# Two-layer hybrid decoder trunk on one core: mLSTM chunks normalised inside the next chunk, a two-pass gate unit, and four changed orders

## Chip, cores and metric

The kernel runs on one core of one Trainium2 chip. The metric is the device time of one launch in microseconds (us), taken as the median of several runs. Matmuls run on TensorE (PE in the profile), elementwise work on VectorE (DVE) and ScalarE (ACT), weight splitting on GpSimd (POOL), and the weight loads are issued by SyncE (SP).

## The reference, cut to what matters

Two layers, then a final RMSNorm. Each layer reads 1024 tokens of width 1024:

```python
h = rmsnorm(x, norm_mix)
z = h @ w_in          # rq rk rv rg | pu | mq mk mv mo | mi mf (4 + 4 gate columns)
y_ret  = retention(rq, rk, rv, rg, positions, ret_gn)     # rotary q and k, chunks of 128
y_pool = pool_mix(pu, pool_w, pool_scale)                 # windows 2, 4, 8, 16, then a linear map
y_ml   = mlstm(mq, mk, mv, mo, mi, mf, ...)               # 8 chunks of 128 tokens, 4 heads of 96
x = x + concat(y_ret, y_pool, y_ml) @ w_out
x = x + (silu(gate) * up) @ w_down                        # SwiGLU, d_ff 2816
x = x + sigmoid(rmsnorm(x, norm_ple) @ w_ple_gate) * (p_i @ w_ple_proj)
```

In `mlstm` each chunk's output `num / den` goes through `head_norm`: the mean over the 96 channels of a head is taken off, and the rest is multiplied by `rsqrt(var + eps)`. The result is multiplied by a gain and by `sigmoid(o)`. All is in float32.

## The kernel before, in words

**Numbers in two parts.** To keep float32 accuracy at the speed of the reduced float type (fp32r), every operand of the large products is split into a high part (`w_hi`, `h_hi`, made by ScalarE's Copy) and the remainder (`w_lo` by GpSimd, `h_lo` by VectorE). `three_passes` then issues three matmuls for each 128x128 weight tile and half of 512 tokens: hi by hi, lo by hi, hi by lo.

**Units and halves.** The columns of `w_in` are cut into 27 units of 128 columns: unit 0 (`U_GATES`) holds the 8 mLSTM gate columns and zeros beside them, then q, k, v and o of the mLSTM, the retention gate, the two pooling units and nine retention units (q, k, v for each of three head pairs). A unit is two halves (512 tokens each) of 8 tiles by 3 matmuls, written to one of four PSUM banks of `proj`. Weights pass a ring of three slots: ScalarE makes the high part (`units_high`), GpSimd the low part (`split`), always two units ahead. VectorE's `evacuate` takes each half out of PSUM.

**One written order.** `macro_schedule` returns a list (`MACRO`) of steps. Every engine walks the same list and does its own part of each step, so a step's place in the list sets its place in every engine's queue; semaphores join them. For each mLSTM chunk n the list has `ml_a` (transposes and the scores on TensorE; decay and mask on VectorE and ScalarE), one half of a unit, `ml_b` (numerator, carried state, and the chunk's division, mean and variance on VectorE) and the other half. After the last chunk's `ml_a`, for which no half is left, `ml_b` follows directly. `gate_funcs` then takes three sigmoids and three silus on ScalarE and, after them, one `Sqrt` over the variances of all eight chunks; `ml_norm` takes the reciprocal and multiplies the eight chunks; `ml_fin` transposes 24 blocks of 128x128 into the four `aux` banks and applies gate and gain; `pool_sums` makes the windows' sums on VectorE, `pool` the pooling products. The retention passes follow, again with one half of a unit between their steps.

**The start.** In layer 0 the first two units run as `x` arrives, tile by tile (`first_units`): VectorE makes eight low parts (L612), then seven sums of squares (L619). After tile 7 of unit 0 TensorE runs the token sums (`sums`, L2046), which wait for the last of those seven. GpSimd splits the weights of unit 2 once the last low part is made (`first_lo`).

**The layer boundary.** Layer 1's gate unit waits tile by tile for the next layer's `h_lo` (L568). Unit 2's high part is made after the token root on ScalarE.

**The last FFN block.** `ffn_blocks` on ScalarE, in the last of 20 blocks: step i copies, makes high parts of operands and of the next units, loads the stored activations (`load_pair`) and, in steps 2 to 5, makes two activation high parts each (`act_high`), the pair before having to be loaded.

**The end.** VectorE adds the last two squares to a running sum (`gate_square(L, 14)` and `(L, 15)`), TensorE sums over partitions, ScalarE takes the root, VectorE scales the second half of the output.

## Time and profile before

| | |
|---|---|
| median of 3 runs | 2525.93 us (2525.21 to 2527.05) |
| the profiled execution, its own time | 2527.18 us |
| its span, first to last instruction | 2525.1 us |
| TensorE busy | 2485.7 us, 98% of the span |
| TensorE idle while it waited, by name | 28.8 us in 7 groups |
| VectorE, ScalarE, GpSimd busy | 1238.0, 853.7, 992.1 us |
| mean granted TensorE clock | 0.994 of full speed |

The profiled execution lies 1.25 us above the median, and 2.1 us of its time lie outside its span. A matmul's end is modelled in the profile, and matmuls overlap there, so distances between their starts say more than their durations.

### The profile page before, as it was taken

How to read it: one execution, taken by the hardware profiler on the slowest of the kernel's cores; microseconds unless marked ns; L12 is line 12 of the kernel's file. 1: busy time of each engine (PE TensorE's matmuls, PEld its weight loads, DVE VectorE, ACT ScalarE, POOL GpSimd, SP SyncE). 2: the span in 40 equal slices, each digit the busy share in tenths (PEclk: the TensorE clock that was granted, in tenths of full speed). 3: DMA queues.
4: the chain of work that ended last, by engine and by line, in shares of the span. 5: the costliest groups of instructions: out<-in, count | busy, mean ns of one | idle time of the engine just before them, and what ended most of it. 6: DMA issues, size and time to landing. Idle time of an engine off the chain costs nothing.

```text
span 2525.1 us, 29697 instructions
## 1 busy us (share of the span) xinstructions
PE 2485.7 (98%) x11844; PEld 2052.7 (81%) x11844; DVE 1238.0 (49%) x1746; ACT 853.7 (34%) x1237; POOL 992.1 (39%) x596
## 2 busy tenths in 40 slices
PE   7999999999999999999999999999999999999997
PEld 5888788888888878888888888888888888888885
DVE  7856756454333352332585667546443333423335
ACT  4221225433333341234333121334333333322253
POOL 3211112177788742212121111222877887222220
PEclk9999999999999999999999999999999999999998
DMA  4322223122322252311142112311223223422111
GB/s 157 93 67 51 71 63 109 34 92 76 96 79 76 82 202 80 104 50 50 42 145 80 51 47 67 101 60 66 76 76 95 80 76 101 164 104 73 51 50 67
DMA packets 62904, 208.64 MB, mean 83 GB/s; under 512 B 8872, under 2 KB 17320, under 8 KB 58416
## 3 DMA queue, kind: packets, MB, share of 16 engines
q1 hardware_dynamic: 34848, 120.60, 15.2%
q10 hardware_dynamic: 27920, 86.16, 9.9%
q8 instruction: 94, 1.54, 0.2%
q14 instruction: 42, 0.34, 0.0%
HBM read 161.08 MB, written 32.54 MB: 77 GB/s over the span
## 4 chain that ended last, share of the span: by engine, by line
PE 97%; DVE 1%; ACT 1%; DMA 1%; issue 0%; POOL 0%; ACTq 0%; DVEq 0%; POOLq 0%
PE proj L1908 20%; PE proj L1910 20%; PE proj L1909 20%; PE proj L2002 5%; PE proj L2004 5%; PE proj L2003 5%; PE aux L2002 5%; PE aux L2004 5%; PE aux L2003 5%; PE aux L2046 1%; PE aux L2146 1%; PE aux L2137 1%; PE aux L2127 0%; PE aux L2232 0%; PE aux L2237 0%
## 5 line engine op out<-in xcount | busy, mean ns | idle before, releaser
L1859 POOL TENSOR_TENSOR w_lo<-w_raw,w_hi 128x1024 fp32r<-128x1024 f32 (+1 forms) x145 | 366.9, 2531 | 1312.2 <-ACT w_hi L1440 1312.0
L1908 PE MATMUL proj<-h_hi,w_hi 128*128 128x512 f32 x1792 | 711.9, 397 | 12.8 <-DVE h_lo L612 12.8
L1909 PE MATMUL proj<-h_hi,w_lo 128*128 128x512 f32 x1792 | 700.5, 391 | 0.0
L1910 PE MATMUL proj<-h_lo,w_hi 128*128 128x512 f32 x1792 | 700.4, 391 | 0.0
L1908 PEld LDWEIGHTS proj<-h_hi,w_hi 128*128 128x128 f32 x1792 | 338.2, 189 | 86.8 <-issue 16.5
L1909 PEld LDWEIGHTS proj<-h_hi,w_lo 128*128 128x128 f32 x1792 | 338.4, 189 | 71.8 <-issue 3.4
L1910 PEld LDWEIGHTS proj<-h_lo,w_hi 128*128 128x128 f32 x1792 | 338.1, 189 | 71.0
L1440 ACT ACTIVATE w_hi<-w_raw 128x1024 fp32r<-128x1024 f32 (+1 forms) x143 | 147.0, 1030 | 448.2 <-PE proj L1910 340.3
L1001 DVE TENSOR_TENSOR x<-x,proj 128x512 f32<-128x512 f32 x128 | 87.7, 687 | 407.3 <-PE proj L1910 407.1
L1866 POOL TENSOR_TENSOR w_lo<-w_raw,w_hi 128x512 fp32r<-128x512 f32 x120 | 183.6, 1531 | 88.5 <-ACT w_hi L1426 88.5
L1866 POOL TENSOR_TENSOR w_lo<-turns,w_hi 128x512 fp32r<-128x512 f32 x120 | 180.4, 1504 | 62.9 <-ACT w_hi L1426 62.9
L1908 PE MATMUL proj<-ffn_b,w_hi 128*128 128x512 f32 x320 | 124.7, 390 | 1.8 <-POOL w_lo L1859 1.8
L1910 PE MATMUL proj<-ffn_b,w_hi 128*128 128x512 f32 x320 | 124.6, 389 | 0.0
L2002 PE MATMUL proj<-h_hi,w_hi 128*128 128x512 f32 x320 | 124.6, 389 | 0.0
L2003 PE MATMUL aux<-h_hi,w_lo 128*128 128x512 f32 x320 | 124.5, 389 | 0.0
L2004 PE MATMUL aux<-h_lo,w_hi 128*128 128x512 f32 x320 | 124.5, 389 | 0.0
L1909 PE MATMUL proj<-ffn_b,w_lo 128*128 128x512 f32 x320 | 124.5, 389 | 0.0
L2004 PE MATMUL proj<-h_lo,w_hi 128*128 128x512 f32 x320 | 124.5, 389 | 0.0
L2002 PE MATMUL aux<-h_hi,w_hi 128*128 128x512 f32 x320 | 124.5, 389 | 0.0
L2003 PE MATMUL proj<-h_hi,w_lo 128*128 128x512 f32 x320 | 124.5, 389 | 0.0
L1426 ACT ACTIVATE w_hi<-turns 128x512 fp32r<-128x512 f32 x120 | 75.5, 629 | 139.5 <-PE proj L2004 98.6
L1426 ACT ACTIVATE w_hi<-w_raw 128x512 fp32r<-128x512 f32 x120 | 75.0, 628 | 140.6 <-PE aux L2004 93.0
(280 smaller groups left out, 4052.1 us busy)
## 6 DMA issues: line engine op xcount, KB each, us to landing
w_raw<-weights SPq DMA_DIRECT2D x170, 512.0 KB, 3.7
act_spill<-act ACTq DMA_DIRECT2D x44, 512.0 KB, 5.5
turns<-weights SPq DMA_DIRECT2D x40, 512.0 KB, 4.3
h_whole<-act_spill ACTq DMA_DIRECT2D x12, 1024.0 KB, 8.5
ffn_b_whole<-act_spill ACTq DMA_DIRECT2D x8, 1024.0 KB, 5.8
w_raw<-weights SPq DMA_DIRECT2D x16, 384.0 KB, 3.1
rows<-ret_qkv ACTq DMA_DIRECT2D x40, 128.0 KB, 2.3
x<-x_in ACTq DMA_DIRECT2D x8, 512.0 KB, 8.5
```

The costliest lines, as they stand in the source:

```text
L1001: v.tensor_tensor(x[:, m, hs(h)], x[:, m, hs(h)], pbank(u, k), ALU.add).then_inc(emptied[bank(u, k)].sem, 1)
L1426: a.activation(operand_slot(L, b, i)[0], block_weights(L, b)[i], ACT.Copy).then_inc(operand_hi.sem, 1)
L1440: a.activation(whi[:, slot, 0:n], raws[raw_slot][:, 0:n], ACT.Copy).then_inc(unit_hi.sem, 1)
L1859: g.tensor_tensor(wlo[:, slot, 0:n], w, whi[:, slot, 0:n].bitcast(F32), ALU.subtract).then_inc(weights_ready.sem, 1)
L1866: g.tensor_tensor(lo, block_weights(L, b)[i], hi.bitcast(F32), ALU.subtract).then_inc(operand_ready.sem, 1)
L1908: pe.matmul(out, wh, rhi, start=first, stop=False)
L1909: pe.matmul(out, wl, rhi, start=False, stop=False)
L1910: return pe.matmul(out, wh, rlo, start=False, stop=final)
L2002: pe.matmul(out, wh[:, o], hi, start=first and j == 0, stop=False, skip_group_check=True)
L2003: pe.matmul(out, wl[:, o], hi, start=False, stop=False, skip_group_check=True)
L2004: ins = pe.matmul(out, wh[:, o], lo, start=False, stop=j == 3, skip_group_check=True)
L2046: pe.matmul(abank(name), mean_all, acc[:, h, :], start=True, stop=True).then_inc(aux_done.sem, 1)
```

## The change

Six things change.

1. **mLSTM normalisation.** The root of each chunk's variance is taken by ScalarE in the next chunk's `ml_a`, as `Ln` and `Exp(-0.5 x)` (`ml_root`), and the multiplication by it stands at the end of the next chunk's `ml_b`. Only the last chunk's is left after the loop. The single `Sqrt` and the reciprocal go.
2. **Halves around the last chunk.** The two halves of the first retention unit stand around the last `ml_b`, as in the other chunks; the later units move up by as much. `ml_fin` is cut in two: 12 transposes for each half of the tokens, in three banks, with a unit's half between.
3. **Orders before the first retention pass.** The first pair's units come as k, q, v (`ret_unit`); the pooling sums are cut in four parts on VectorE (`pool_sum`), two of them inside the first retention pass, and the pooling products stand before `ret_y` of that pass. The buffers change with them: the sums use `rows`, and the exchange of k's and q's halves goes to others.
4. **The gate unit in two passes.** Its 64 low columns are written into the empty columns 64 to 127 of the high tile (`gate_low` on GpSimd, half as many elements), so one stationary tile gives both: `two_passes` multiplies it by `h_hi` and by `h_lo`. `evacuate` takes both halves of the partitions, and one add on VectorE joins them.
5. **Waits and orders.** GpSimd's split of unit 2 at the start waits for the last sum of squares (`first_sum`). In the last FFN block the high parts 2 and 3 move from step 3 to step 4 and all of 2 to 5 stand there.
6. **The end.** The last two squares are not added on VectorE; TensorE takes them as two more matmuls into the same bank.

```diff
     for n in range(NCH):
-        m.append(("ml_a", n))
-        if n < NCH - 1:
-            m.append(("half", U_MO + n + 1, 0))
-        m.append(("ml_b", n))
-        if n < NCH - 1:
-            m.append(("half", U_MO + n + 1, 1))
-    m += [("gate_funcs",), ("ml_norm",), ("unit", U_RET), ("ml_fin",), ("pool_sums",), ("unit", U_RET + 1),
-          ("unit", U_RET + 2), ("pool",)]
-    m += [("rope_k", 0), ("rope_add", 0), ("rope_q", 0)]
+        u = U_MO + n + 1 if n < NCH - 1 else U_RET
+        m += [("ml_a", n), ("half", u, 0), ("ml_b", n), ("half", u, 1)]
+    m += [("gate_funcs",), ("ml_fin", 0), ("ml_norm",), ("half", U_RET + 1, 0), ("ml_fin", 1), ("half", U_RET + 1, 1),
+          ("rope_k", 0), ("rope_add", 0), ("half", U_RET + 2, 0), ("pool_sum", 0, 0), ("pool_sum", 0, 1),
+          ("half", U_RET + 2, 1), ("rope_q", 0)]
     for p in range(PAIRS - 1):
         for i, step in enumerate(("", "turn", "scores", "state", "ret_y", "spread")):
             if step == "spread":
                 m.append(("rope_add", p + 1))
+            if p == 0 and step == "ret_y":
+                m.append(("pool",))
             m.append((step, p))
+            if p == 0 and step in ("turn", "scores"):
+                m.append(("pool_sum", 1, ("turn", "scores").index(step)))
...
-    "ml_fin": lambda *a: [(("yt", j, h), (2 * j + h) % 4) for j in range(MC) for h in range(2)],
+    "ml_fin": lambda h: [(("yt", j, h), (j + 3 * h) % 4) for j in range(MC)],
...
                 if u == U_GATES:
-                    src, scale, dst = src[0:64], scale[0:64], mix[0:64, 0, sl]
+                    v.tensor_tensor(mix[0:64, 0, sl], src[0:64], scale[0:64], ALU.mult).then_inc(vec_step.sem, 1)
+                    step_at(L)
+                    src, scale, dst = src[64:128], scale[64:128], mix[0:64, 2, sl]
...
+                v.tensor_tensor(mix[0:64, 0, :], mix[0:64, 0, :], mix[0:64, 2, :], ALU.add).then_inc(vec_step.sem, 1)
+                v.wait_ge(vec_step.sem, step_at(L))
...
                 v.wait_ge(vec_step.sem, step_at(L, ("ml_var", n)))
-
-            def ml_norm(L):
-                v.wait_ge(ml_rt.sem, ml_rt.at(L, 1))
-                v.reciprocal(stat[:, :, :], stat[:, :, :]).then_inc(vec_step.sem, 1)
-                v.wait_ge(vec_step.sem, step_at(L))
-                for n in range(NCH):
-                    hx = vm[:, n, :].rearrange("p (h d) -> p h d", h=MH)
...
+                if n > 0:
+                    ml_norm(L, n - 1)
+
+            def ml_norm(L, n):
+
+                v.wait_ge(ml_rt.sem, ml_rt.at(L, n + 1))
+                hx = vm[:, n, :].rearrange("p (h d) -> p h d", h=MH)
+                v.tensor_tensor(hx, hx, stat[:, n, :].unsqueeze(2).to_broadcast([P, MH, MD]),
+                                ALU.mult).then_inc(vec_step.sem, 1)
+                count(("ml_y", n))
...
                     result_part(0, range(5, 6))
                     gate_out(L, 15)
-                    gate_square(L, 14)
-                    gate_square(L, 15)
...
-                        if last and 2 <= i <= 5:
-                            act_high(L, 2 * i - 4)
-                            act_high(L, 2 * i - 3)
+                        if last:
+                            for f in {2: (0, 1), 4: (2, 3, 4, 5), 5: (6, 7)}.get(i, ()):
+                                act_high(L, f)
...
+            def ml_root(L, n):
+
+                a.wait_ge(vec_step.sem, mark_at(L, ("ml_var", n)))
+                a.activation(stat[:, n, :], stat[:, n, :], ACT.Ln, bias=eps_c, scale=1.0 / MD).then_inc(ml_log.sem, 1)
+                a.wait_ge(ml_log.sem, ml_log.at(L, n + 1))
+                a.activation(stat[:, n, :], stat[:, n, :], ACT.Exp, scale=-0.5).then_inc(ml_rt.sem, 1)
...
+                        if n > 0:
+                            ml_root(L, n - 1)
...
+                            if i == 2:
+                                ml_root(L, NCH - 1)
-
-                        a.wait_ge(vec_step.sem, mark_at(L, ("ml_var", NCH - 1)))
-                        a.activation(stat[:, :, :], stat[:, :, :], ACT.Sqrt, bias=eps_c,
-                                     scale=1.0 / MD).then_inc(ml_rt.sem, 1)
...
+            def gate_low(hi, whole):
+
+                hi3 = hi.rearrange("p (k c) -> p k c", c=P)
+                whole3 = whole.rearrange("p (k c) -> p k c", c=P)
+                return g.tensor_tensor(hi3[:, :, 64:128], whole3[:, :, 0:64], hi3[:, :, 0:64].bitcast(F32), ALU.subtract)
...
                     if u == RING - 1:
-                        g.wait_ge(first_lo, KC)
+                        g.wait_ge(first_sum, KC - 1)
...
+            def two_passes(out, slot, col, rhi, rlo, first, final):
+
+                both = whi[:, slot, col:col + P]
+                pe.matmul(out, both, rhi, start=first, stop=False)
+                return pe.matmul(out, both, rlo, start=False, stop=final)
...
-            sums(DEPTH, -16, 0, (1,))
+            last_row = ("row", 0, 1)
+            pe.wait_ge(sq_added.sem, sq_added.at(DEPTH, -2))
+            pe.wait_ge(aux_read(last_row), aux_free_at(DEPTH, last_row))
+            pe.matmul(abank(last_row), mean_all, acc[:, 1, :], start=True, stop=False)
+            for j in (14, 15):
+                pe.wait_ge(sq_made.sem, sq_made.at(DEPTH, j - 15))
+                ins = pe.matmul(abank(last_row), mean_all, sqr[:, j % 2, :], start=False, stop=j == 15)
+            ins.then_inc(aux_done.sem, 1)
```

How the written order moves TensorE's work at the last chunk of layer 0: first before the change (the first transposes and scores of chunk 7, its two product groups, then the first retention unit, later the 24 transposes of `ml_fin`, whose input is `ml_v`; the projection rows between are left out).

```order
L1910 MATMUL proj<-h_lo,w_hi 128x512
L2118 MATMUL aux<-const,ml_qk 128x96 x4
L2122 MATMUL aux<-const,ml_v 128x128 x3
L2127 MATMUL aux<-ml_qk 128x128 x4
L2137 MATMUL aux<-ml_vx,ml_s 128x97 x4
L2146 MATMUL aux<-ml_c,ml_qk 128x97 x4
L1908 MATMUL proj<-h_hi,w_hi 128x512
...
L2163 MATMUL aux<-const,ml_v 128x128 x24
```

And the same place after the change, where 24 projection matmuls (one half of a unit) stand at each line of dots.

```order
L2164 MATMUL aux<-ml_qk 128x128 x4
L1937 MATMUL proj<-h_hi,w_hi 128x512
...
L2174 MATMUL aux<-ml_vx,ml_s 128x97 x4
L2183 MATMUL aux<-ml_c,ml_qk 128x97 x4
L1937 MATMUL proj<-h_hi,w_hi 128x512
...
L2200 MATMUL aux<-const,ml_v 128x128 x12
...
L2200 MATMUL aux<-const,ml_v 128x128 x12
```

The products that read `ml_s` now come one half later than the scores from which `ml_s` is made, and the transposes are in two groups.

ScalarE in chunk 1 of layer 0, before the change: copy of `ml_vx`, Exp of the decay `ml_d`, four loads of the next decay rows, the next unit's high part.

```order
L1662 ACTIVATE ml_vx<-aux 128x4x96
L1665 ACTIVATE ml_d<-ml_d 128x512
L1670 DMA ml_d<-rows_spill 128x128 x4
L1440 ACTIVATE w_hi<-w_raw 128x1024
L1662 ACTIVATE ml_vx<-aux 128x4x96
```

The same chunk after the change, where `stat` holds the variances.

```order
L1677 ACTIVATE ml_vx<-aux 128x4x96
L1680 ACTIVATE ml_d<-ml_d 128x512
L1685 DMA ml_d<-rows_spill 128x128 x4
L1583 ACT_TABLE_LOAD
L1583 ACTIVATE stat<-stat,small 128x4
L1585 ACT_TABLE_LOAD
L1585 ACTIVATE stat<-stat 128x4
L1448 ACTIVATE w_hi<-w_raw 128x1024
```

Four instructions stand between the decay loads and the high part, two of them loads of a function table, in each chunk.

## Rows read from the trace of the kernel before

**Rows 1.** The page, busy time: engine, us, share of span, instructions.

```profile
PE 2485.7 (98%) x11844; PEld 2052.7 (81%) x11844; DVE 1238.0 (49%) x1746; ACT 853.7 (34%) x1237; POOL 992.1 (39%) x596
```

**Rows 2.** Waits of TensorE: line, waited for, us in total, times, longest.

```profile
PE aux L2137 <- DVE ml_s L788: 4.5, 2, 2.3
PE aux L2046 <- DVE square_sum L586: 4.3, 1, 4.3
PE aux L2046 <- issue: 4.1, 1, 4.1
PE proj L1908 <- POOL w_lo L1859: 1.8, 1, 1.8
PE aux L2163 <- DVE ml_v L842: 0.9, 1, 0.9
PE aux L2163 <- DVE mix L853: 0.4, 1, 0.4
```

**Rows 3.** Timeline of TensorE, steady projection: start, us, what.

```profile
20.21 0.39 PE L1910 MATMUL proj<-h_lo,w_hi 128*128 128x512 f32 x1
...
30.41 0.39 PE L1910 MATMUL proj<-h_lo,w_hi 128*128 128x512 f32 x1
```

**Rows 4.** Line L619 on VectorE at the start: ns min/median/max, first and last start.

```profile
L619 DVE TENSOR_TENSOR square_sum<-square_sum,mix x6: 1224/1226/3236, 24.1 to 34.2; 128x1024 f32<-128x1024 f32 x6
```

**Rows 5.** Timeline of GpSimd at the start, the split of unit 2.

```profile
22.96 2.75 POOL L1853 TENSOR_TENSOR w_hi<-w_raw,zero 128x1024 fp32r<-128x1024 f32 x1 [8.41 <-DVE h_lo L612]
25.78 3.26 POOL L1859 TENSOR_TENSOR w_lo<-w_raw,w_hi 128x1024 fp32r<-128x1024 f32 x1
```

**Rows 6.** Timeline of TensorE, chunks 6 and 7 of layer 0.

```profile
235.59 1.06 PE L2127 MATMUL aux<-ml_qk 96*128 96x128 f32 x8
...
243.72 0.84 PE L2153 MATMUL aux<-ml_vx,ml_kw 128*96 128x97 f32 x8
...
249.92 0.49 PE L2118 MATMUL aux<-const,ml_qk 96*128 96x96 f32 x4
...
250.59 1.06 PE L2127 MATMUL aux<-ml_qk 96*128 96x128 f32 x8
...
268.34 0.60 PE L2163 MATMUL aux<-const,ml_v 128*128 128x128 f32 x4
```

**Rows 7.** Timeline of TensorE, chunk 7 of layer 1 and the transposes.

```profile
1494.16 1.06 PE L2127 MATMUL aux<-ml_qk 96*128 96x128 f32 x8
...
1513.52 3.10 PE L2163 MATMUL aux<-const,ml_v 128*128 128x128 f32 x24
```

**Rows 8.** Windows: stretch, length, busy of PE, PEld, DVE, ACT, POOL, granted clock.

```profile
303.60:348.50 44.90, 44.90 (x301) 36.46 (x300) 23.33 (x38) 11.43 (x15) 7.17 (x3) 1.00 0.23 63
1485.00:1505.00 20.00, 17.73 (x94) 15.41 (x93) 13.12 (x32) 9.84 (x11) 2.35 (x1) 0.83 0.12 35
```

**Rows 9.** Timeline of VectorE, chunk 7 of layer 0, first and last of `ml_b`.

```profile
256.03 0.56 DVE L795 TENSOR_TENSOR ml_tmp<-aux,ml_cols 128x388 f32<-128x388 f32 x1 [2.17 <-PE aux L2146]
...
260.41 0.55 DVE L833 TENSOR_REDUCE stat<-ml_tmp 128x4 f32<-128x384 f32 x1
```

**Rows 10.** Timelines of ScalarE and GpSimd, last FFN block of layer 0.

```profile
908.79 2.01 ACT L1479 ACTIVATE ffn_b<-ffn_b_whole 128x1024 fp32r<-128x1024 f32 x2 [2.19 <-DMA ffn_b_whole<-act_spill]
...
911.92 2.93 POOL L1859 TENSOR_TENSOR w_lo<-w_raw,w_hi 128x1024 fp32r<-128x1024 f32 x1 [5.12 <-ACT w_hi L1440]
```

**Rows 11.** Timelines of VectorE and GpSimd at the layer boundary.

```profile
1274.62 5.39 DVE L568 SCALAR_TENSOR_TENSOR h_lo<-x,early,h_hi 128x512 fp32r<-128x512 f32 x8
...
1285.04 4.75 POOL L1859 TENSOR_TENSOR w_lo<-w_raw,w_hi 128x1024 fp32r<-128x1024 f32 x2 [18.06 <-ACT w_hi L1440]
...
1289.12 0.69 DVE L672 TENSOR_TENSOR conv_raw<-proj,rstd 128x512 f32<-128x512 f32 x1 [3.12 <-PE proj L1910]
```

**Rows 12.** Timeline of ScalarE at the end.

```profile
2511.72 1.28 ACT L1353 ACT_TABLE_LOAD   x1
2514.60 0.69 ACT L1353 ACTIVATE rstd<-aux,small 128x512 f32<-128x512 f32 x1 [1.60 <-PE aux L2046]
```

More of the change, by code:

```diff
@@ L230, with ret_unit @@
 ROW_OF = {key: t for t, (key, _) in enumerate(LOADS)}
+def ret_unit(p, w):
+    return U_RET + 3 * p + ((1, 0, 2)[w] if p == 0 else w)
 def ring_slot(L, u):
@@ L280, in build @@
         r_cos, r_swap = rows[:, 0, :], rows[:, 1, :]
+        pool_t = rows
         small = sb("small", [P, 64])
@@ L670, in evacuate @@
                     p, w = divmod(u - U_RET, 3)
+                    if p == 0:
+                        w = (1, 0, 2)[w]
                     dst = rqkv[:, p % 2, w, sl]
@@ L895, in turn_parts @@
             def turn_parts(L, p, which, to, other):
-                u = U_RET + 3 * p + which
+                u = ret_unit(p, which)
                 v.wait_ge(emptied[bank(u, 0)].sem, emptied_at(L, u, 0))
@@ L910, in turn_add, with k_parts, rope_add, rope_q @@
                     v.wait_ge(vec_step.sem, step_at(L, ("roped", p, which, h)))
+            def k_parts(p):
+                return (r_cos, r_swap) if p > 0 else (T0[:, :], QX[:, :])
             def rope_k(L, p):
-                if p == 0:
+                turn_parts(L, p, 1, *k_parts(p))
+            def rope_add(L, p):
+                if p > 0:
+                    v.wait_ge(aux_done.sem, aux_at(L, ("rv", p - 1, 1)))
+                turn_add(L, p, 1, KR, *k_parts(p))
+            def rope_q(L, p):
+                if p > 0:
+                    v.wait_ge(vec_step.sem, mark_at(L, ("q_xi", p - 1)))
+                else:
                     v.wait_ge(trig_spread, 64)
@@ L917, in rope_k @@
                         v.wait_ge(turns_back, 16)
-                turn_parts(L, p, 1, r_cos, r_swap)
-            def rope_add(L, p):
-                if p > 0:
-                    v.wait_ge(aux_done.sem, aux_at(L, ("rv", p - 1, 1)))
-                turn_add(L, p, 1, KR, r_cos, r_swap)
-            def rope_q(L, p):
-                if p > 0:
-                    v.wait_ge(vec_step.sem, mark_at(L, ("q_xi", p - 1)))
-                one, other = (r_cos, r_swap) if p > 0 else (T0[:, :], SC0[:, :])
+                one, other = (r_cos, r_swap) if p > 0 else (KZ[:, :], SC0[:, :])
                 turn_parts(L, p, 0, one, other)
@@ L1265, in _ @@
                     elif what == "ml_norm":
-                        ml_norm(L)
+                        ml_norm(L, NCH - 1)
                     elif what == "ml_fin":
-                        ml_fin(L)
-                    elif what == "pool_sums":
-                        pool_sums(L)
+                        ml_fin(L, *args)
+                    elif what == "pool_sum":
+                        pool_sum(L, *args)
                     elif what == "rope_k":
@@ L1570, in _ @@
             by = "p (n c) -> p n c"
+            def ml_root(L, n):
[3 more added lines that the diff above has]
+                a.activation(stat[:, n, :], stat[:, n, :], ACT.Exp, scale=-0.5).then_inc(ml_rt.sem, 1)
             def swap_halves(L, p, which, to):
-                u = U_RET + 3 * p + which
+                u = ret_unit(p, which)
                 for h in range(2):
@@ L1702, in _ @@
                             a.dma_start(x[:, 0:3, :], kept_d[:, 0:3, :]).then_inc(reloaded[1], 16)
-                    elif what == "scores" and args[0] < PAIRS - 1:
-                        swap_halves(L, args[0] + 1, 0, r_swap)
+                    elif what == "pool_sum" and args == (1, 1):
+                        a.wait_ge(vec_step.sem, mark_at(L, ("pooled", 1)))
+                        swap_halves(L, 1, 0, r_swap)
+                    elif what == "rope_q" and args[0] == 0:
+                        swap_halves(L, 0, 0, SC0)
+                    elif what == "rope_k" and args[0] == 0:
+                        swap_halves(L, 0, 1, QX)
+                    elif what == "scores" and args[0] == 1:
+                        swap_halves(L, 2, 0, r_swap)
                     elif what == "ret_y":
@@ L1917, in product @@
                         ready(i, k)
-                    last = three_passes(out, slot_w, wk + col, rhi(k), rlo(k), i == 0, i == len(ks) - 1)
+                    last = passes(out, slot_w, wk + col, rhi(k), rlo(k), i == 0, i == len(ks) - 1)
                 return last
```

77 lines of the change are left out of this document (36 added, 41 removed).

## The prediction

> **What bounds the kernel now.** I read the page first: TensorE is busy for 2485.7 of 2525.1 us [rows 1]. So only two things can shorten the run: fewer matmuls, or fewer of the 39 us in which TensorE does nothing (the first input apart). The waits of TensorE name them [rows 2]: 4.5 us for `ml_s` (two waits, one in each layer's chunk 7), 4.3 us for the last sum of squares, 4.1 us at the start ahead of the same line, 1.8 us for a low part of weights, and 0.9 and 0.4 us at the 24 transposes. The reader should see how short that list is: every other engine is hidden nearly everywhere, so what the change adds on VectorE, ScalarE and GpSimd costs nothing unless it reaches one of these places or makes a new one.
>
> The second view is the steady timeline [rows 3]: 45 matmuls of 512 columns start between 20.21 and 30.41 us, 0.227 us apart. A half of a unit (24 of them) is 5.44 us.
>
> **Chunk 7, both layers.** An ordinary chunk takes from the first scores of chunk 6 to those of chunk 7, 250.59 - 235.59 = 15.00 us [rows 6]. In it stand two halves and all the groups. From chunk 7's scores (L2127) to the transposes of `ml_fin` there will be the same two halves, and the groups without the state's product (0.84 us) and without the next chunk's first transposes (250.59 - 249.92 = 0.67 us): 13.5 us. Before, that way takes 268.34 - 250.59 = 17.75 us in layer 0 [rows 6] and 1513.52 - 1494.16 = 19.36 us in layer 1 [rows 7]. The gains are **4.3 and 5.9 us**. Of the 10.2 us only 4.5 are the wait itself; the rest is the clock after it: in the stretch with layer 1's wait the granted clock is 0.83 [rows 8], the lower of the two levels for part of it. I take the whole, since TensorE then has no gap there; the lower bound is 4.5, if the clock falls anyway.
>
> The cover for the new half: `ml_s` is made while one half (5.44 us) runs, as in chunks 0 to 6, of which none appears in the waits.
>
> **The root per chunk.** ScalarE gets two table loads and two small functions per chunk. One load is 1.28 us [rows 12], so about 3.2 us with the functions, behind which the next high part of weights waits. That part is needed more than one unit (10.9 us) later, and ScalarE is 34% busy [rows 1]: cost 0. VectorE gets one multiplication of some 0.6 us per chunk behind `ml_b`; what is queued behind it is the evacuation of the second half and then `ml_s`, which has half a unit of time. Cost 0.
>
> For the last chunk the normalisation is on a longer chain. Its products end about 0.8 + 5.4 + 1.8 us after its scores, near 258.6; VectorE's `ml_b` took from 256.03 to 260.96, 4.9 us [rows 9], so the variance is there at 263.5, root and multiplication at about 267.6. TensorE needs it for the second group of transposes: 250.6 + 13.5 + half of the 24 transposes (1.4) + one half of a unit = 270.9. Slack 3.3 us: cost 0. The first group reads chunks 0 to 3, normalised long before. So the two waits at the transposes go: **1.3 us** [rows 2], layer 0 only.
>
> A rule of the Trainium skill is weighed here (ScalarE: Activation LUTs, "Table sets: the hidden batching unit"): Ln and then Exp share a set and need one load, and a load is about 2.7 us. The order shows two loads, and the trace has 1.28 us for one. By the page's 2.7 us and two loads the slack of 3.3 us would shrink to about 0.5 us; by one load it would stay above 3. The sum is the same by either.
>
> **The start.** In layer 0 the gate unit's 16 fewer matmuls (16 x 0.227 = 3.6 us) lie ahead of a wait of 4.1 us [rows 2]: they only make it longer, gain 0. What ends this wait is VectorE's chain of sums: six adds from 24.1 to 34.2 + 1.2 = 35.4 us, median 1226 ns but longest 3236 [rows 4]. The long ones stand where GpSimd splits unit 2, 22.96 to 29.04 us [rows 5]. With that split behind the sums, six adds at about 1.3 us start to start are 7.9 us instead of 11.4: 3.5 us. GpSimd's gate low parts are half as large, which also lets the first low parts of VectorE start somewhat earlier: 0.4. I take **3.9 us**, bounds 0 (something else ends the chain) and 4.8. Unit 2's split then ends near 36.5 us; TensorE needs it after the token sums and the rest of unit 1, some 9 us after the sums begin, near 40.5: hidden.
>
> **The gate unit in layer 1.** Here 3.6 us of matmuls go, but three others set the pace. VectorE makes eight low parts from 1274.62 to 1280.0 [rows 11], 0.67 us each, and a tile now needs only 2 x 0.227 = 0.45 us, so TensorE catches up and loses some 0.6 us. Then unit 2 needs its low part: GpSimd starts it at 1285.04, behind a high part that ScalarE makes after the token root, not after TensorE; the first of two ends about 1287.4 [rows 11]. Unit 1 ended at 1289.1 before (the evacuation waits for TensorE until then). It would now end near 1286.1, and TensorE waits until 1287.5. Gain **1.5 us**; bounds 0 and 3.6. The extra evacuations and the add on VectorE (about 2.5 + 1.2 us) lie under units 1 and 2.
>
> **The last FFN block.** In layer 0 ScalarE waits 2.19 us for a load before `act_high` 2 and 3, from 908.79, and the high part of the next unit comes behind them; GpSimd's low part (911.92, 2.93 us) holds TensorE for 1.8 us [rows 2, 10]. With the two high parts moved behind it, that unit's are ready about 2.5 us sooner. The parts 2 and 3 are needed two products and two tiles' worth later. Gain **1.8 us**, in layer 1 nothing, where no such wait is listed.
>
> **The end.** TensorE's last sum starts 0.7 us sooner (no VectorE add behind the last square), and two of its three products are done ahead. ScalarE has its table loaded at 2513.0 and then idles 1.60 us [rows 12]. Gain between 0.7 and 1.6; TensorE no longer idles for 4.3 us at a stretch before it, so I take the warmer end, **1.5 us**.
>
> **The retention and pooling orders.** No wait of TensorE stands there, so nothing can be won, and the number of product groups is the same. VectorE takes over some 8 us of sums in the first pass, where it is busy 23.3 of 44.9 us [rows 8]: cost 0.
>
> **The sum.** 4.3 + 5.9 + 1.3 + 3.9 + 1.5 + 1.8 + 1.5 = 20.2 us. The profiled execution took 2527.18 us, so 2507.0 for one like it; it lies 1.25 us above the median of 2525.93, hence **2505.7 us** for the median.
>
> **The rivals.**
> - *As above*, chance 0.60, own range 2503 to 2509.
> - *The start is not GpSimd's doing.* The sums end where they did, the 3.9 us are lost: 2509.6. For it: the start is also when the input lands; against it: the median add is short and only those under GpSimd's work are long. Chance 0.10.
> - *The clock falls elsewhere.* New short waits (layer 1's 1.4 us ahead of unit 2, the gaps between tiles of the gate unit) bring the lower clock that chunk 7's no longer brings, and only the 4.5 us of wait are won: 5.7 us lost, 2511.4. For it: a wait of 2.3 us was enough to lower it [rows 2, 8]; against it: each of the new ones is shorter than that. Chance 0.12.
> - *The gate unit pays in full in layer 1*, if ScalarE and GpSimd reach unit 2 sooner: 2.1 us more, 2503.6. Chance 0.08.
> - *The last chunk's normalisation comes late.* Each us beyond the slack of 3.3 is lost in both layers; with 5 us more on the chain 3.4 us in all, 2509. Chance 0.05.
> - *Slower.* The pooling sums of the second group hold the exchange of q's halves (`swap_halves` waits for `pooled`), VectorE then waits for it in `rope_q`, and all evacuations queue behind. TensorE stands still once VectorE is more than two halves behind. The 20.2 us are used up if each layer's first pass loses 10.1 us there, which needs VectorE work of 45 us or more in a pass of 45; it has about 23.3 + 8. For slower by over 0.2% it takes 12.6 us per layer. Chance 0.02. Some other loss of 15 us or more, or no effect at all: 0.03.
>
> A measurement of this kernel can tell about 0.2% (5 us) from no change. All cases but the last two are faster by more than that: faster 0.95, within 0.2% 0.03, slower 0.02. The bounds of the terms give 2502 (all at their best: 23.9 us) and 2517 (start and gate unit 0, chunk 7 4.5, end 0.7: 8.3 us); leaving out the tail above 2513 keeps 8 in 10: **2502 to 2513**.
>
> **What would show it.** In the waits of TensorE: no `ml_s`, no `ml_v`, none for a low part at the last FFN block; a new wait of 1 to 2 us for `w_lo` at the start of layer 1; at the start a wait of similar length as before, but ending near 31.5 us. 15.0 us per chunk as before, 13.5 from chunk 7's scores to the first transposes; granted clock 1.0 in both. On VectorE the six adds all near 1.23 us. Wrong would make it: a new name in the list inside the mLSTM loop or the first retention pass, or a lower clock in the layer boundary.

## The result: 24 to 25 us less, 20 predicted

| | before | after |
|---|---|---|
| median of 4 runs each, one chip | 2526.49 us (2525.21 to 2528.22) | 2502.83 us (2501.94 to 2503.8) |
| profiled execution, time and span | 2527.18, 2525.1 us | 2501.94, 2499.9 us |
| mean granted clock | 0.994 | 0.999 |

The recorded ratio is 0.9901, with a 95% interval of 0.9889 to 0.9913. Of the median that the prediction started from (2525.93 us) that is 2500.9 us: the sign and most of the size came as forecast, but the time lies below 2505.7 us and just outside the range of 2502 to 2513. The two medians alone differ by 23.7 us, a ratio of 0.9906, which would be 2502.3 us and just inside. So the miss of the range is a matter of a microsecond, while the gain lies above the forecast 20.2 us over the whole interval (22 us at 0.9913).

Two of the four runs after took 2501.94 and 2502.06 us, the other two 2503.6 and 2503.8 us. The profiled one is the fastest, so the readings below, which add up to 25.2 us, tell of the shorter kind.

The page after, busy time, against [rows 1]: TensorE's own busy time shrank by 13.4 us, its idle time by about 12.

```profile
PE 2472.3 (99%) x11816; PEld 2043.4 (82%) x11816; DVE 1265.1 (51%) x1748; ACT 899.2 (36%) x1297; POOL 991.0 (40%) x596
```

The waits of TensorE after, against [rows 2] (line, waited for, us in total, times, longest). Gone are `ml_s`, `ml_v`, `mix`, the last `square_sum` and the low part of the FFN block. New is a wait of 0.9 us for a low part, at the start of layer 1, and at the end two short waits for the last squares (1.2 us together) stand where one of 4.3 us stood.

```profile
PE proj L1944 <- DVE h_lo L618: 12.6, 2, 11.4
PE aux L2083 <- issue: 2.1, 1, 2.1
PE aux L2345 <- ACT squares L1381: 1.2, 2, 0.7
PE proj L1937 <- POOL w_lo L1888: 0.9, 1, 0.9
```

**The start.** VectorE's adds after (all instructions of line L625, against [rows 4]), none stretched:

```profile
L625 DVE TENSOR_TENSOR square_sum<-square_sum,mix x6: 1225/1226/1227, 23.0 to 29.6; 128x1024 f32<-128x1024 f32 x6
```

GpSimd's split of unit 2 after, behind them (against [rows 5]), and TensorE's token sums:

```profile
31.00 1.89 POOL L1879 TENSOR_TENSOR w_hi<-w_raw,zero 128x1024 fp32r<-128x1024 f32 x1 [17.52 <-DVE square_sum L625]
32.97 2.39 POOL L1888 TENSOR_TENSOR w_lo<-w_raw,w_hi 128x1024 fp32r<-128x1024 f32 x1
```

```profile
30.96 1.96 PE L2083 MATMUL aux<-square_sum,const 128*128 128x512 f32 x4 [2.12 <-issue]
32.35 0.80 PE L1937 MATMUL proj<-h_hi,w_hi 128*128 128x512 f32 x1
```

The same place before, which the prediction did not look at: the four sums start at 35.55, the next matmul 2.76 us later (after: 1.39 us), and the following ones stand 0.43 us apart for a while, not 0.227.

```profile
35.55 3.75 PE L2046 MATMUL aux<-square_sum,const 128*128 128x512 f32 x4 [4.07 <-issue]
38.31 1.42 PE L1908 MATMUL proj<-h_hi,w_hi 128*128 128x512 f32 x1
39.52 0.63 PE L1909 MATMUL proj<-h_hi,w_lo 128*128 128x512 f32 x1
39.95 0.63 PE L1910 MATMUL proj<-h_lo,w_hi 128*128 128x512 f32 x1
```

Windows of before and then of after (busy by engine, the granted clock third from the end) say why: the mean granted clock is 0.66 before and 1.00 after.

```profile
31.00:41.00 10.00, 5.93 (x12) 3.08 (x11) 4.15 (x5) 2.34 (x3) 0.00 (x0) 0.66 0.07 27
```

```profile
28.00:38.00 10.00, 7.88 (x31) 5.57 (x30) 4.29 (x7) 3.81 (x5) 4.28 (x2) 1.00 0.15 50
1470.00:1490.00 20.00, 20.00 (x109) 17.07 (x108) 16.52 (x31) 12.10 (x15) 4.79 (x2) 1.00 0.17 47
```

**Chunk 7.** TensorE after, layer 0, scores (L2164), the products with `ml_s` one half later, and the first transposes, against [rows 6]: 257.12 - 243.47 = 13.65 us (before 17.75). In layer 1 it is 1490.18 - 1476.53 = 13.65 us as well (before 19.36), and the last row of the windows above shows full clock there, where [rows 8] had 0.83.

```profile
243.47 1.06 PE L2164 MATMUL aux<-ml_qk 96*128 96x128 f32 x8
249.84 1.03 PE L2174 MATMUL aux<-ml_vx,ml_s 128*128 128x97 f32 x8
...
257.12 1.15 PE L2200 MATMUL aux<-const,ml_v 128*128 128x128 f32 x9
```

The first group counts 12, of which this stretch holds 9; the second starts at 263.92. The last chunk's normalisation on ScalarE and VectorE is done in time, at 261.7:

```profile
258.11 0.30 ACT L1583 ACTIVATE stat<-stat,small 128x4 f32<-128x4 f32 x1 [0.63 <-DVE stat L845]
258.43 1.28 ACT L1585 ACT_TABLE_LOAD   x1
259.72 0.21 ACT L1585 ACTIVATE stat<-stat 128x4 f32<-128x4 f32 x1
```

```profile
261.16 0.55 DVE L854 TENSOR_TENSOR ml_v<-ml_v,stat 128x384 f32<-128x384 f32 x1
```

**Where the time came from.** Lay the starts of TensorE's groups in the two profiled executions beside each other; the table gives how much the distance between them grows at each place:

| place | predicted | measured |
|---|---|---|
| start, to chunk 0's first transposes (145.04 to 137.93) | 3.9 | 7.1 |
| chunk 7, layers 0 and 1 | 4.3, 5.9 | 4.1, 5.7 |
| transposes of `ml_fin`, layers 0 and 1 (4.46 to 2.46, 2.85 to 2.46) | 1.3, 0 | 2.0, 0.4 |
| last FFN block, layer 0 | 1.8 | 2.1 |
| gate unit, layer 1 | 1.5 | 2.4 |
| end | 1.5 | 1.6 |
| all else (retention and pooling orders) | 0 | -0.2 |
| sum | 20.2 | 25.2 |

### The profile page after: what moved, and what is told of

Its sections match the earlier page's. It is cut to its first block, busy times and chain, and to the rows that moved or that the text cites. A ratio compares the mean times of both kernels' runs of the same rounds, so it can differ in the third digit from the quotient of the medians.

```text
span 2499.9 us, 29701 instructions
## 1 busy us (share of the span) xinstructions
PE 2472.3 (99%) x11816; PEld 2043.4 (82%) x11816; DVE 1265.1 (51%) x1748; ACT 899.2 (36%) x1297; POOL 991.0 (40%) x596
## 4 chain that ended last, share of the span: by engine, by line
PE 97%; DVE 1%; ACT 1%; issue 0%; DMA 0%; POOL 0%; ACTq 0%; DVEq 0%; POOLq 0%
PE proj L1937 20%; PE proj L1939 20%; PE proj L1938 20%; PE proj L2039 5%; PE aux L2039 5%; PE aux L2041 5%; PE proj L2041 5%; PE aux L2040 5%; PE proj L2040 5%; PE aux L2164 1%; PE aux L2183 1%; PE aux L2174 1%; PE aux L2269 0%; PE aux L2274 0%; PE aux L2240 0%; PE aux L2227 0%
## 5 line engine op out<-in xcount | busy, mean ns | idle before, releaser
L1937 PE MATMUL proj<-h_hi,w_hi 128*128 128x512 f32 x1760 | 695.4, 395 | 0.9 <-POOL w_lo L1888 0.9
L1939 PE MATMUL proj<-h_lo,w_hi 128*128 128x512 f32 x1760 | 686.5, 390 | 0.0
L1938 PE MATMUL proj<-h_hi,w_lo 128*128 128x512 f32 x1760 | 685.9, 390 | 0.0
L1937 PEld LDWEIGHTS proj<-h_hi,w_hi 128*128 128x128 f32 x1760 | 330.7, 188 | 71.6 <-issue 3.1
L1938 PEld LDWEIGHTS proj<-h_hi,w_lo 128*128 128x128 f32 x1760 | 330.8, 188 | 69.2 <-issue 2.4
L1939 PEld LDWEIGHTS proj<-h_lo,w_hi 128*128 128x128 f32 x1760 | 330.5, 188 | 69.0
L2039 PE MATMUL proj<-h_hi,w_hi 128*128 128x512 f32 x320 | 124.6, 389 | 0.0
L2041 PE MATMUL proj<-h_lo,w_hi 128*128 128x512 f32 x320 | 124.6, 389 | 0.0
L2040 PE MATMUL proj<-h_hi,w_lo 128*128 128x512 f32 x320 | 124.6, 389 | 0.0
```

The lines of the kernel that those rows point to most:

```text
L1937: pe.matmul(out, wh, rhi, start=first, stop=False)
L1938: pe.matmul(out, wl, rhi, start=False, stop=False)
L1939: return pe.matmul(out, wh, rlo, start=False, stop=final)
L2039: pe.matmul(out, wh[:, o], hi, start=first and j == 0, stop=False, skip_group_check=True)
L2040: pe.matmul(out, wl[:, o], hi, start=False, stop=False, skip_group_check=True)
L2041: ins = pe.matmul(out, wh[:, o], lo, start=False, stop=j == 3, skip_group_check=True)
```

## The experiments

Each kernel is the changed one with one edit, unless it says otherwise. Spans are compared with the changed kernel's 2499.9 us, and places with its trace; line numbers shift by up to 14 between kernels. Where no median is given there was one run, so the reading rests on its trace.

### The start: one wait of GpSimd, both ways

```diff
 if u == RING - 1:
-    g.wait_ge(first_sum, KC - 1)
+    g.wait_ge(first_lo, KC)
```

> The changed kernel, but GpSimd's split of unit 2 at the start waits for the last low part again, as before. The change's start gained 7.1 us in the trace (chunk 0 begins at 137.93 instead of 145.04), where the prediction had 3.9. Theory A, split and clock: the adds stretch back to about 11.4 us, the token sums start near 34.5 instead of 30.96, TensorE's wait ahead of them is 5 to 6 us, the clock falls after it and costs 2.5 to 3 us more: 6 to 7 us slower than the changed kernel, chunk 0 near 144.5. Rival B, the stretch of adds alone: 3.5 us slower, chunk 0 near 141.5, clock still high. Rival C, the two-pass gate unit made the start faster: under 1 us slower.

Median 2508.01 us (2507.14 to 2508.32), span 2506.2, 6.3 us longer. The adds are stretched again, and behind TensorE's wait the matmuls stand at the spacing of the low clock:

```profile
L625 DVE TENSOR_TENSOR square_sum<-square_sum,mix x6: 1224/1226/3232, 22.9 to 33.1; 128x1024 f32<-128x1024 f32 x6
```

```profile
34.40 3.75 PE L2083 MATMUL aux<-square_sum,const 128*128 128x512 f32 x4 [5.24 <-issue]
37.16 1.42 PE L1937 MATMUL proj<-h_hi,w_hi 128*128 128x512 f32 x1
38.38 0.63 PE L1938 MATMUL proj<-h_hi,w_lo 128*128 128x512 f32 x1
```

The sums start 3.4 us later, chunk 0 is 6.4 us later: the clock behind the wait costs 2.9 us on top of the stretched adds. That is theory A in the trace; by the medians the kernel is 5.2 us slower.

The same edit the other way, in the kernel before (`first_lo` becomes `first_sum`, nothing else changed):

> The kernel before with one wait changed: GpSimd's split of unit 2 at the start waits for the last sum of squares. Theory A: the adds take 7.9 us, the sums start near 32; TensorE has its 16 extra matmuls still to do until about 31.3, so it waits under 1 us, the clock stays high, and the kernel is 6 to 7 us faster than before, all of the start's gain. Rival C (the two-pass gate unit is part of it): 3 to 4 us faster at most.

Median 2522.8 us (2519.95 to 2526.76), ratio to before 0.9983 (0.9973 to 0.9992), span 2519.9, 5.2 us shorter. TensorE's wait ahead of the sums is 0.46 us, they start at 31.98 and take 1.39 us, chunk 0 is 6.1 us earlier than before. So this one wait gave 6.1 of the 7.1 us: 3.6 us by the adds and 2.5 us by the clock. Layer 0's transposes then wait as before, and two low parts are waited for where before had one, which gives 1.0 us back in layer 1's last FFN block. So the start confirms theory A, but the whole run lies between its 6 to 7 us and rival C's 4: 5.2 us by the spans, 4.3 by the ratio. Four of the ten runs took 2525.5 to 2526.8 us, hardly less than the kernel before; the traced one (2522.01 us) is of the shorter kind, and what the longer ones lost was not traced.

### The gate unit: two passes, and GpSimd's half-size low part

Three passes for unit 0 in both layers, no `gate_low`, no added evacuations:

```diff
-passes = two_passes if u == U_GATES else three_passes
+passes = three_passes
...
-gate_low(whi[:, slot, 0:n], w).then_inc(weights_ready.sem, 1)
+g.tensor_tensor(wlo[:, slot, 0:n], w, whi[:, slot, 0:n].bitcast(F32),
+                ALU.subtract).then_inc(weights_ready.sem, 1)
```

> The changed kernel with the gate unit in three passes again (normal low tile, no joint tile, no second evacuation and no add). Theory A: nothing in layer 0, since TensorE waits for the sums there (chunk 0 of layer 0 within 0.7 us of 137.93), and 2.4 us slower in layer 1: together about 2.5 us slower. Rival: the gate unit counts in both layers, 16 x 0.227 = 3.6 us each, 6 to 7 us slower.

2505.39 us, span 2503.3, 3.4 us longer. Chunk 0 of layer 0 is 1.0 us later, that of layer 1 3.45: layer 1's share is 2.4 us. This is theory A, a loss in layer 1 alone, but for the 1.0 us at the start. There TensorE waits 0.40 us for sums at 32.00, with two passes 2.12 us, and for the second tile's low part 0.33 us, with two passes 1.18. So 2.6 of the 16 matmuls' 3.6 us went into two waits, nearly as predicted. The other 1.0 us is VectorE's: with halved low parts GpSimd is done with its first splits at 13.47 instead of 14.53 us, and VectorE's eight low parts take 11.79 instead of 13.14 us.

GpSimd's low part of layer 1's gate unit done twice, with the same result:

```diff
 if u == U_GATES:
+    gate_low(whi[:, slot, 0:n], w).then_inc(w_hi_made, 1)
+    highs[0] += 1
+    g.wait_ge(w_hi_made, highs[0])
     gate_low(whi[:, slot, 0:n], w).then_inc(weights_ready.sem, 1)
```

> The changed kernel, with the gate unit's low part of layer 1 computed twice by GpSimd (the same values, so nothing of the result changes): its work there is as long as before, about 2.7 us. It tests why layer 1's gate unit gained 2.4 us and not 1.5. Theory: GpSimd's shorter work lets VectorE's first four low parts of h take 3.8 us instead of 4.9, and everything behind them at the layer boundary comes 1.1 us sooner; with the work doubled they take 4.9 us again and the kernel is 1.0 to 1.2 us slower. Rival, the 0.9 us came from TensorE alone: no difference (within 0.3 us in the trace).

2503.19 us, span 2501.0, 1.1 us longer, all of it in the gate unit of layer 1. VectorE's first four low parts beside GpSimd's work, in the changed kernel and then here:

```profile
1241.44 3.77 DVE L574 SCALAR_TENSOR_TENSOR h_lo<-x,early,h_hi 128x512 fp32r<-128x512 f32 x4
```

```profile
1241.98 1.35 POOL L1856 TENSOR_TENSOR w_hi<-w_raw,w_hi 128x512 fp32r<-128x512 f32 x1 [18.04 <-ACT w_hi L1448]
```

```profile
1241.49 4.82 DVE L574 SCALAR_TENSOR_TENSOR h_lo<-x,early,h_hi 128x512 fp32r<-128x512 f32 x4
```

```profile
1242.03 3.06 POOL L1856 TENSOR_TENSOR w_hi<-w_raw,w_hi 128x512 fp32r<-128x512 f32 x2 [18.04 <-ACT w_hi L1448]
```

1.1 us of the 2.4 come from GpSimd's shorter instruction, not from TensorE's fewer matmuls. The chain behind these low parts starts 1.1 us sooner in the changed kernel: ScalarE's high part of unit 2 at 1267.51 instead of 1268.62, GpSimd's low part at 1268.72 instead of 1269.83.

### Chunk 7: the halves' place, and what the root in the loop costs

```diff
-m += [("ml_a", n), ("half", u, 0), ("ml_b", n), ("half", u, 1)]
+m += [("ml_a", n), ("half", u, 0), ("ml_b", n), ("half", u, 1)] if n < NCH - 1 else [
+    ("ml_a", n), ("ml_b", n), ("half", u, 0), ("half", u, 1)]
```

> The changed kernel with one row of the order back as before: chunk 7's scores, then its products at once, then the two projection halves together; everything else stays changed. Theory A (the gain of 4.1 and 5.7 us is the wait for ml_s and the lower clock behind it): a wait for ml_s of 2.2 to 2.6 us in both layers, a granted clock below 1 in the microseconds behind it, the run 8 to 11 us slower than the changed kernel, about 2512. Theory B (only the wait counts, the clock's part was some other step of the change, the normalisation inside the chunks or the split transposes): the waits are there, the rest of the chunk takes as long as in the changed kernel, 4.5 to 5.5 us slower, about 2508.

Median 2517.76 us (2515.64 to 2518.14), span 2514.6, 14.7 us longer (7.6 and 7.1 in layers 0 and 1), more than either theory had. The waits for `ml_s` are 4.2 and 4.6 us, where the kernel before, with the same order, had 2.3 in each. In VectorE's `ml_b` of chunk 6 one small instruction takes 1.98 us instead of the 0.17 of its likes; GpSimd's low part stands beside it.

```profile
240.11 0.55 DVE L838 TENSOR_REDUCE small<-ml_v 128x4 f32<-128x384 f32 x1
240.70 1.98 DVE L840 TENSOR_SCALAR small<-small 128x4 f32<-128x4 f32 x1
```

```profile
240.26 2.40 POOL L1889 TENSOR_TENSOR w_lo<-w_raw,w_hi 128x1024 fp32r<-128x1024 f32 x1 [13.38 <-ACT w_hi L1449]
```

The stretched instruction ends at 242.68, GpSimd's at 242.66. Layer 1 has the same: a multiplication from 1480.21 takes 2.77 us, GpSimd's low part runs from 1480.17 to 1482.57. It is not this edit's doing: in the changed kernel, too, `ml_b` of every chunk but the first has one such instruction, 1.5 to 2.8 us long (1.98 us at 240.72 in chunk 6), and in the kernel before `ml_b` has none. In the kernel before that low part began at 242.00, as chunk 6's products did, mostly in VectorE's idle time. In the changed order it begins 3.7 us behind chunk 6's products (236.60 is the last of them), since ScalarE's two table loads stand ahead of its high part. The Trainium skill (SBUF — State Buffer, "SBUF: two separate sides") has VectorE and GpSimd share a port pair that one instruction holds to its end; the ends at 242.68 and 242.66 agree.

The test of that: the same kernel, with each high part ahead of the root in ScalarE's queue.

```diff
 if n > 0:
+    units_high(L, (U_MO + n + 1 if n < NCH - 1 else U_RET) + 2)
     ml_root(L, n - 1)
```

> The bare last chunk of the run before, and in each chunk ScalarE makes the next unit's high part ahead of the two table loads, Ln and Exp, no longer behind them. Theory A (the wait for ml_s of 4.2 and 4.6 us, where the kernel before had 2.3 and 2.2, is so long since the root moves the high part 3 us later and with it GpSimd's low part, which then stands beside VectorE's ml_b of chunk 6 and stretches one of its instructions by about 2 us): GpSimd's low part starts about 3.2 us earlier, no VectorE instruction of chunk 6's ml_b is stretched, the two waits are 2.3 to 2.6 us, some 4 us faster than the bare last chunk: about 2513.5. Theory B (VectorE is late through its own added multiplication and the root's other work): the waits stay above 3.8 us and the time within 1 us of the bare last chunk, 2517.

Median 2512.37 us (2507.28 to 2513.67), span 2510.2, 4.4 us shorter than the bare last chunk: theory A. GpSimd now works ahead of `ml_b`, the same VectorE instruction is short, and the waits of 2.35 and 2.36 us are nearly those of before (GpSimd, VectorE, TensorE):

```profile
235.63 2.35 POOL L1890 TENSOR_TENSOR w_lo<-w_raw,w_hi 128x1024 fp32r<-128x1024 f32 x1 [12.80 <-ACT w_hi L1449]
```

```profile
241.19 0.17 DVE L840 TENSOR_SCALAR small<-small 128x4 f32<-128x4 f32 x1
```

```profile
PE aux L2176 <- DVE ml_s L801: 4.7, 2, 2.4
```

With the collision gone, the bare last chunk costs 4.2 us in layer 0 and 5.7 in layer 1. These are the two terms of chunk 7, measured by their removal: 4.7 us of wait and 5.2 of clock. The clock's part is not there in every run: one of the four took 2507.28 us, 5.0 us less than the traced one, with a mean granted clock of 0.999 instead of 0.996. It was not traced, so that its clock stayed up behind both waits is likely but not shown.

What the normalisation in the loop is worth was asked by taking all eight behind it: `ml_norm` ahead of `ml_fin(0)`, one `Ln` and one `Exp` over all chunks, then eight multiplications.

```diff
-if n > 0:
-    ml_norm(L, n - 1)
...
 elif what == "ml_norm":
-    ml_norm(L, NCH - 1)
+    for n in range(NCH):
+        ml_norm(L, n)
...
```

> The changed kernel with the normalisation of all eight chunks behind the loop: one Ln and one Exp over all chunks on ScalarE, then eight multiplications on VectorE, all ahead of the first transposes; halves and transposes stay in the changed order. Theory A (the normalisation inside the chunks is what lets the transposes follow on chunk 7's halves): VectorE needs eight times 0.55 us and ScalarE two table loads behind the last variance, so TensorE waits 5 to 8 us ahead of the first transposes in each layer, and the clock falls behind it: 12 to 20 us slower. Theory B (the second of chunk 7's halves and the queue of fills in TensorE cover it): a wait of at most 2 us per layer, 4 us slower or less, and then the new place of the halves alone made the gain.

2513.51 us, span 2511.4, 11.5 us longer: just short of theory A's 12 to 20, far above theory B's 4. TensorE waits 3.4 us per layer for VectorE's eight multiplications (3.84 us), and the low clock adds 1.8 us in layer 0 and 2.8 in layer 1. The wait is shorter than expected: one half stands ahead of it in TensorE's queue, and ScalarE has loaded its first table already at 251.25, during the last `ml_b`.

```profile
260.75 1.58 PE L2197 MATMUL aux<-const,ml_v 128*128 128x128 f32 x12 [3.40 <-DVE ml_v L852]
```

So neither part pays much alone. With the halves moved but the roots behind the loop 11.5 of the 12.2 us of chunk 7 and the transposes are given back; with the roots in the loop but the halves together, 14.7, or 10.3 where the high part stands ahead of the root.

### The last FFN block and the end

```diff
-for f in {2: (0, 1), 4: (2, 3, 4, 5), 5: (6, 7)}.get(i, ()):
+for f in {2: (0, 1), 3: (2, 3), 4: (4, 5), 5: (6, 7)}.get(i, ()):
```

> The changed kernel with the high parts of the last FFN block in the order of before (0 and 1, 2 and 3, 4 and 5, 6 and 7). Theory A: the next layer's high part of weights is ready 2.2 us or more later in layer 0, behind ScalarE's wait for the spilled block, TensorE waits 1.8 to 2.1 us for the low part there and nowhere else, 2.1 us slower than the changed kernel. Theory B (this term was won by something else, since everything arrives earlier now): no wait for w_lo in layer 0's FFN block, within 0.3 us.

2503.69 us, span 2501.6, 1.7 us longer: neither theory. The wait for a low part (third name in the waits) is there in both layers, 0.7 us each, and each block is 0.9 us longer.

```profile
PE proj L1937 <- POOL w_lo L1888: 2.3, 3, 0.9
```

ScalarE's wait for the stored block shows why it is less than before in layer 0, where it was 2.19 us [rows 10]:

```profile
894.08 2.01 ACT L1487 ACTIVATE ffn_b<-ffn_b_whole 128x1024 fp32r<-128x1024 f32 x2 [0.71 <-DMA ffn_b_whole<-act_spill]
```

The load was issued at 887.09 and waited for until 894.08, 7.0 us; before it was 900.33 to 908.79, 8.5 us. In layer 1 of the kernel before, with the same old order, the load issued at 2143.91 was used at 2150.25 without a wait. So the new order is worth as much as that load is late: 2.1 us in layer 0 and nothing in layer 1 of the kernel before, 0.9 us in each layer here. What makes the load land earlier or later was not found out.

```diff
 gate_out(L, 15)
+gate_square(L, 14)
+gate_square(L, 15)
...
-last_row = ("row", 0, 1)
...
-    ins = pe.matmul(abank(last_row), mean_all, sqr[:, j % 2, :], start=False, stop=j == 15)
-ins.then_inc(aux_done.sem, 1)
+sums(DEPTH, -16, 0, (1,))
```

> The changed kernel with the end of before: VectorE's squares of the last two tiles ahead of its last add, and TensorE sums the one added tile behind it instead of three tiles of which only the last is late. Theory A: TensorE's last wait grows from 0.7 to above 2 us, ScalarE idles 1 to 1.6 us behind its table load, 1.3 to 1.7 us slower than the changed kernel. Theory B: the table load of 1.28 us on ScalarE covers a good part of it, 0.7 us slower or less.

2505.2 us, span 2503.1, 3.2 us longer, but 1.6 of these arose at the start, which this edit doesn't touch (next section). The end is worth 1.6 us, theory A. TensorE's last sum waits 4.30 us for VectorE's last add and ScalarE idles 1.60 us, as before [rows 12].

```profile
2490.51 2.07 PE L2085 MATMUL aux<-square_sum,const 128*128 128x512 f32 x2 [4.30 <-DVE square_sum L592]
```

### How the start varies

This run's start, by chance, is the third case of a long wait there: the adds ended where they did in the changed kernel, but TensorE came to the sums 0.7 us earlier and waited 2.77 us. The four sums took 2.31 us instead of 1.39; the granted clock is 0.50 from 31.4 to 34.7 us.

```profile
30.92 3.30 PE L2085 MATMUL aux<-square_sum,const 128*128 128x512 f32 x4 [2.77 <-issue]
33.23 1.42 PE L1939 MATMUL proj<-h_hi,w_hi 128*128 128x512 f32 x1
```

The changed kernel once more, unedited:

> The changed kernel once more, for the spread of the start: in the runs with its start so far TensorE waited 1.65 to 2.77 us ahead of the first sums, and only behind the wait of 2.77 us did the next matmuls stand 0.43 us apart, 1.6 us lost. Theory A (the length of this wait depends on when the input lands, and the lower clock follows from a long one): a wait below 2.2 us and chunk 0's transposes within 0.2 us of 137.9, or a wait above 2.7 and transposes 1.5 us later. Theory B (the lower clock there has nothing to do with the wait): one without the other.

2502.42 us. The wait was 1.73 us, the sums started at 31.44 and took 1.39 us, chunk 0's transposes 0.5 us later than in the other run: theory A by the clock, but its 0.2 us was too narrow, since the first load lands at different times: GpSimd's first split, which waits for it, starts at 4.60 us in the changed kernel's profile and at 5.15 us here. The two longer runs of the changed kernel lie about 1.7 us above the two shorter ones, as much as this low clock costs; they were not traced, so that it is the cause is not shown.

### A version beyond the change

The new wait of 0.92 us in layer 1 has its high part behind the token root in ScalarE's queue. One line puts it ahead:

```diff
 if what == "norm":
+    if L > 0:
+        units_high(L, U_GATES + 2)
     root(L, 0)
```

> The changed kernel, and in layer 1 ScalarE makes unit 2's high part ahead of the root of the token sums, which it now stands behind. Theory A (that wait of 0.92 us for the low part is set by the place of the high part in ScalarE's queue): the high part starts 2.5 us or more earlier, TensorE's wait for w_lo goes, the rest of the run 0.7 to 0.9 us earlier: about 2502.0 by the median, to be told by the trace. Theory B (its place in the ring or its load holds it, or GpSimd's earlier low part stretches VectorE's low parts of the layer's input): the high part starts where it did or VectorE's chain is as much later, within 0.2 us.

Median 2501.65 us (2501.38 to 2503.08), ratio to before 0.9898 (0.9883 to 0.9913), span 2499.6. ScalarE makes the part at 1263.04, GpSimd follows at 1264.25 instead of 1268.72, and TensorE no longer waits:

```profile
1263.04 1.05 ACT L1448 ACTIVATE w_hi<-w_raw 128x1024 fp32r<-128x1024 f32 x1
```

```profile
1264.25 2.40 POOL L1890 TENSOR_TENSOR w_lo<-w_raw,w_hi 128x1024 fp32r<-128x1024 f32 x1 [13.04 <-ACT w_hi L1448]
```

At the start this run was 0.57 us behind the changed kernel's profile, at chunk 0 of layer 1 it was 0.28 us ahead: 0.85 us won between them, theory A. By the medians it can't be told from the changed kernel.

## Where the prediction was right, and the step that failed

- **Chunk 7 (10.2 us predicted, 9.8 measured).** Right, the clock's half of it too: taken away again it is 9.9 us. "Cost 0" for the root and the multiplication in the loop was right for the time but not for its reason ("ScalarE is 34% busy"). The root does push GpSimd's low part into VectorE's chain, in every chunk but the first, and makes `ml_s` of chunk 7 1.8 to 2.2 us later; the half of a unit between scores and products hides it. Had the halves stayed together, the change would have paid 4.4 us for it.
- **Transposes (1.3 predicted, 2.4 measured).** The waits went, as said. The groups got shorter as well, in layer 1 too (2.85 to 2.46 us), where no wait is listed: the 24 in one group had starts 0.17 to 0.31 us apart in places, those in groups of 12 stand 0.11 us apart throughout. That part has no run of its own.
- **The last chunk's slack.** Variance at 258.1 instead of 263.5, multiplication ended at 261.7 instead of 267.6, needed at 263.9 instead of 270.9. All three lie 5 to 7 us earlier than in the working, which had left out that the start comes sooner; the slack of 2.2 us instead of 3.3 was enough. The trace has two table loads per chunk of 1.28 us, as the order showed. The Trainium skill's single load for `Ln` and `Exp` (ScalarE: Activation LUTs, "Table sets: the hidden batching unit") is not what this program does.
- **The start (3.9 predicted, 7.1 measured) is the step that failed.** "six adds at about 1.3 us start to start are 7.9 us instead of 11.4: 3.5 us" was right: the adds gave 3.6. "GpSimd's gate low parts are half as large ... 0.4" was 1.0. What was missing is the clock: in chunk 7 I counted the matmuls behind the wait, and behind the start's longer wait I did not, though the same kind of row was there to read. It was 2.5 us, and the working had put it at nothing without a reason. The text even said that the wait would be "of similar length as before"; it was 2.1 instead of 4.1 us, and the clock stayed at full. That is in part luck: in another execution of the same start the wait was 2.77 us, the clock fell, and 1.6 of the 2.5 us were lost again. The upper bound of 4.8 us had the same hole, and with it the low end of the range.
- **The gate unit in layer 1 (1.5 predicted, 2.4 measured).** The new wait came where it was forecast, with 0.9 us instead of 1.4. The missing 0.9 is GpSimd's half-size instruction, which frees VectorE (1.1 us by its run); the working credits that effect at the start and leaves it out here.
- **FFN block (1.8, 2.1) and end (1.5, 1.6).** Right in size. For the FFN block the price depends on when a load lands: with the old order it was 2.1 us and nothing in the two layers of the kernel before, and would be 0.9 us in each layer of the changed one.
- **Two sums.** The best bounds that the terms name (4.8 for the start, 3.6 for the gate unit, 1.6 for the end) add up to 23.3 us, not 23.9. And the 39 us in which TensorE does nothing include the 12.8 us for the first input; without them they are 26.6.
- **Rivals.** The sums at the start were GpSimd's doing; the clock fell nowhere new (the granted clock is 1.00 until 2493.8, behind TensorE's last matmul); the first retention pass shows no wait. The gate unit paid more than forecast, but far from in full.

## What to carry to other kernels

A wait of TensorE of two to five microseconds can be worth its length and the slower matmuls behind it: read the spacing of the matmuls behind every wait on the list before pricing it, the one at the start too. An instruction moved on an engine that is "free" can push another one beside VectorE's chain; look at what GpSimd will run beside, not only at whether its result is in time. When a part of a change seems to cost nothing, ask which other part covers it.

## What the runs showed of the hardware

- In the kernel before, the granted clock fell to its lower level (0.50) in three stretches ahead of the end, each at one of TensorE's waits. They can be priced: half of the time that TensorE works inside such a stretch is 2.6, 1.7 and 3.4 us, and the measured costs beyond the waits were 2.5 us (start), 1.8 (chunk 7, layer 0) and 3.4 (layer 1). The same wait of 2.27 us cost more in layer 1 because the stretch there was twice as long.

```profile
33.90:40.70 6.80, 5.16 (x8) 2.83 (x9) 1.46 (x3) 2.04 (x3) 0.00 (x0) 0.50 0.01 2
255.80:259.10 3.30, 3.30 (x10) 2.65 (x9) 2.82 (x8) 3.27 (x4) 0.00 (x0) 0.50 0.01 2
1498.30:1505.00 6.70, 6.70 (x22) 5.73 (x22) 4.03 (x11) 6.67 (x7) 0.00 (x0) 0.50 0.01 2
```

- Over all runs, the clock fell at waits of 2.27, 2.35, 2.77, 3.40, 4.07, 4.16, 4.57 and 5.24 us: 128x512 matmuls behind them stood 0.43 us apart and then 0.227 us again (behind the 2.77 us only the four sums and one more matmul were slow). The price was 1.6 to 3.4 us each. Behind waits of 0.40 to 2.12 us ahead of the token sums (ten runs) the four sums took 1.39 or 1.40 us, where those behind the long ones took 2.3 to 2.8, and behind the wait of 1.82 us for a low part (915.35, before) the matmuls stood 0.23 us apart at once.
- A VectorE instruction of 128x4 elements took 1.98 us instead of 0.17, and one of 128x384 2.77 instead of 0.56; the first ended 0.02 us and the second 0.41 us behind GpSimd's subtraction of 128x1024. Reductions beside it kept their 0.55 us (at 180.21 in the changed kernel, with 2.2 us of GpSimd's instruction left), and an operation of 128x388 that reads PSUM (`aux`) kept its 0.56 us (252.40, with 2.1 us left).
